# Turning x of the state-space part by DMA transposes instead of TensorE, in a two-block model kernel

## Chip, cores and metric

One core of a Trainium2 chip. The metric is the device time of one execution in microseconds (us); the median of three runs of the kernel before is 1522.9 us (1522.6 to 1524.46).

## What is computed

256 tokens of width 1024 go through two layers of a first block and two layers of a second block, all in fp32. The change touches the state-space mixer of the first block:

```python
xbc = jax.nn.silu(causal_depthwise_conv(xbc, conv_w, conv_b))
xs, bm, cm = jnp.split(xbc, [SSD_INNER, SSD_INNER + SSD_GROUPS * SSD_STATE], axis=-1)
dt = jax.nn.softplus(dt_raw + dt_bias)
a = -jnp.exp(a_log)
y = ssd_chunked(xs, dt, a, bm, cm) + d_skip[:, None] * xs
y = y.reshape(bsz, s, SSD_INNER) * jax.nn.silu(z)
```

Inside `ssd_chunked`, tokens come in two chunks of 128. A chunk needs x * dt as rows of tokens, against a decayed lower-triangular product of C and B. The first chunk also leaves a state, B times (x * dt * decay to the end), which the second chunk reads through C. There are four groups of 512 channels (8 heads of 64), called x0 to x3 here.

## The kernel before, in words

**Weights are a stream of chunks.** One chunk is 128 x 2048 fp32 values (1 MB). Chunks 0 to 47 of a layer are the input projection: tile i is chunks 2i and 2i+1, in the order B, C, x0, k0, v0, x1, z0, q0, x2, z1, q2, x3, z2, q4, z3, gs0, gs1, k1, v1, q1, q3, q5, ga0, ga1. Each chunk passes four engines. SyncE loads it (`load`, L605 to L608). ScalarE rounds it to a high part (the "high split", L1187). VectorE subtracts to a low part (the "low split", in the `tt` helper, L1712). TensorE then multiplies high by high, low by high and high by low (L678 to L680; L931 to L933 for B, C and x). Each of the three buffers (raw, high, low) holds three chunks: load c waits for the low split of c-3, the high split of c for the products of c-3, the products of c for the low split of c.

**Slots.** Every engine runs its own loop over c, with a fixed order by hand: first the chunk's split or load, then the other work whose slot is c. TensorE does the other work of slot c in `before(l, c)`, ahead of the products of chunk c. ScalarE and VectorE run about two chunks ahead of TensorE, and SyncE further ahead.

**A group of x.** With i the tile of x_g (2, 5, 8, 11 for g = 0 to 3):

- Slots 2i+4 to 2i+6: VectorE and ScalarE form the convolution in `conv`, channels on partitions; ScalarE's silu (L1280, slot 2i+6) ends it.
- Slot 2i+5, TensorE (L767 to L776): eight 128 x 128 turns of `conv` into PSUM banks 4 and 5.
- Slot 2i+6, TensorE (L789): two row products, which spread the decay rows `DR[0]`; slot 2i+8: the same for `DR[1]`. SyncE brings the rows (`load_rows`, L567 to L575). For g = 1 to 3 it does so in slots 2i+6 and 2i+8. For g = 0 it brings both in slot 13, behind load 13.
- Slot 2i+7, VectorE: five operations of 128 x 512 on the turned x in PSUM: y = D * x (two), x * dt (two, `xdt`), x * dt * decay (`xds`). This is the x block.
- Slot 2i+7, TensorE (L795): the state product into bank 6. ScalarE copies it in slot 2i+8 (L1342).
- Slots 2i+9 and 2i+10, TensorE: eight products per token chunk with `xdt` (L802), then the off product with the state (L807).
- Later slots: VectorE adds, gates and scales y. y is then turned too: GpSimd lays its fp32 words apart into 16-bit halves (L1676), SyncE issues a transposing DMA (`turn_y`, L586 to L595, slot 2i+16, behind the load), GpSimd puts the halves together (L1679), ScalarE and VectorE split y into high and low in slot 2i+16. q and k go the same way (`turn_qk`, L577 to L584; L1669; the merge on ScalarE).

GpSimd's program for this part is one list in order: for n = 0 to 3, halves of q/k tile n, halves of y_n, merge of y_n. All transposes and loads stand in SyncE's one queue, and SyncE waits in order.

The quoted lines are the rows' place in SyncE's loop:

```python
load(l * CHUNKS1 + c, c % RING, l * BLOCKS1 + c, 0, CH)
turn_qk(l, c)
turn_y(l, c)
turn_p(l, c)
...
            if c == (13 if g == 0 else 2 * i + 6 + 2 * t):
                load_rows(l, g, t)
```

Of the kernel before, what the change touches and what calls it, by code (L numbers as in the profile page):

```python
# [18 lines left out]
U16 = mybir.dt.uint16  # L19
# [4 lines left out]
P = 128  # L24
# [119 lines left out]
def build(nc, stream, pars, const1, const2, onehot, relb, final_g, ple_g, w_x, out, rev):  # L144
    ctx = ExitStack()
    with ctx:
# [63 lines left out]
        def words(name, at_col, shape):  # L210
# [41 lines left out]
        y_back = [words("y_turned0", Q_AT + 1024, [2 * T * 512])[:, :], words("y_turned1", Q_AT + 1024, [2 * T * 512])[:, :],  # L252
                  early("y_turned2", 0, 20, 2 * T * 512, U16)[:, :], early("y_turned3", 0, 20, 2 * T * 512, U16)[:, :]]
        pT = E0[:, 1152:1536]
# [118 lines left out]
        xt_ps = signal("xt_ps", GROUPS)  # L373
# [4 lines left out]
        words_split = signal("words_split", 8 + GROUPS)  # L378
        words_turned = [signal("words_turned0", 16 * 6), signal("words_turned1", 16 * 6)]
# [62 lines left out]
        xdt_ready = signal("xdt_ready", GROUPS)  # L442
# [15 lines left out]
        xds_ready = signal("xds_ready", GROUPS)  # L458
# [69 lines left out]
        QK_TURN, Y_TURN = (0, 2, 4, 6, 8, 9, 10, 11), (1, 3, 5, 7)  # L528
        QK_MERGE = (14, 24, 30, 34, 46, 47, 48, 49)
        CONV_AT = 4  # L530
        Y_HIGH, Y_LOW = 16, 16
# [30 lines left out]
        def _(sp):  # L562
# [14 lines left out]
            def turn_qk(l, c):  # L577

                for n, at_c in enumerate(QK_SPLIT):
                    m = QK_TURN[n]  # L580
                    if c == at_c + 3:
                        sp.wait_ge(words_split.sem, words_split.at(l, m + 1))
                        sp.dma_start_transpose(qk_turn[n].rearrange("p (m r) -> p m r", r=P), qk_half[n])\
                            .then_inc(words_turned[m % 2].sem, 16)  # L584

            def turn_y(l, c):  # L586

                for g, i in enumerate(XT):
                    m = Y_TURN[g]
                    if c == 2 * i + 16:  # L590
                        if g == 2:
                            sp.wait_ge(xt_ps.sem, xt_ps.at(l, GROUPS))
                        sp.wait_ge(words_split.sem, words_split.at(l, m + 1))
                        sp.dma_start_transpose(y_back[g].rearrange("p (m r) -> p m r", r=P), y_half[g])\
                            .then_inc(words_turned[m % 2].sem, 16)  # L595
# [26 lines left out]
            for l in range(L):  # L622
                for c in range(1, 70):
                    if l or c > 1:
                        load(l * CHUNKS1 + c, c % RING, l * BLOCKS1 + c, 0, CH)
                    turn_qk(l, c)
                    turn_y(l, c)
                    turn_p(l, c)
                    if l == 0 and c == 2:
                        sp.dma_start(con[:, K_TRI:N_CONST1], const1[:, K_TRI:N_CONST1]).then_inc(masks_loaded, 16)  # L630
                    for g, i in enumerate(XT):
                        for t in range(T):
                            if c == (13 if g == 0 else 2 * i + 6 + 2 * t):
                                load_rows(l, g, t)
# [41 lines left out]
        def _(pe):  # L676
# [40 lines left out]
            def before(l, c):  # L717
# [47 lines left out]
                for g, i in enumerate(XT):  # L765
                    if c == 2 * i + 5:
                        pe.wait_ge(conv_act.sem, conv_act.at(l, 3 + g))  # L767
                        if g == 0:
                            pe.wait_ge(btok_out.sem, btok_out.at(l, 1))
                            pe.wait_ge(cumt_out.sem, cumt_out.at(l, 1))  # L770
                        else:
                            pe.wait_ge(ssd_y.sem, ssd_y.at(l, 2 * g))
                        for t in range(T):
                            for j in range(4):
                                last = turn(ps[:, 4 + t, tok(j)], conv[:, j, tok(t)])
                        last.then_inc(xt_ps.sem, 1)  # L776
                    for t, at_c in ((0, 2 * i + 6), (1, 2 * i + 8)):
                        if c == at_c:

                            if t == 1:  # L780
                                pe.wait_ge(state_out.sem, state_out.at(l, g + 1))
# [10 lines left out]
                    if c == 2 * i + 7:  # L792
                        pe.wait_ge(xds_ready.sem, xds_ready.at(l, g + 1))
                        pe.wait_ge(ssd_exp.sem, ssd_exp.at(l, 2 * g + 1))
                        nc.tensor.matmul(ps[:, 6, :], btok[:, g, :], xds, start=True, stop=True).then_inc(state_ps.sem, 1)  # L795
                for g, i in enumerate(XT):
                    for t, at_c in ((0, 2 * i + 9), (1, 2 * i + 10)):
                        if c == at_c:
                            pe.wait_ge(ssd_m.sem, ssd_m.at(l, 2 * g + t + 1))
                            pe.wait_ge(xdt_ready.sem, xdt_ready.at(l, g + 1))  # L800
# [4 lines left out]
                    if c == 2 * i + 10:  # L805
                        pe.wait_ge(ssd_exp.sem, ssd_exp.at(l, 2 * g + 2))
                        nc.tensor.matmul(ps[:, 7, :], BC[:, 4 + g, tok(1)], state, start=True, stop=True).then_inc(off_ps.sem, 1)  # L807
# [368 lines left out]
        def _(act):  # L1176
# [32 lines left out]
            for l in range(L):  # L1209
# [40 lines left out]
                for c in range(4, CHUNKS1):  # L1250
# [13 lines left out]
                    for n, i in enumerate((0, 1) + XT):  # L1264
                        if c == 2 * i + 5:
                            act.wait_ge(xbc_out.sem, xbc_out.at(l, n + 1))
                            if n > 2:
                                act.wait_ge(xt_ps.sem, xt_ps.at(l, n - 2))
# [55 lines left out]
                    for n in range(8):  # L1324
                        if c == QK_MERGE[n]:
                            m = QK_TURN[n]
                            act.wait_ge(words_turned[m % 2].sem, words_turned[m % 2].at(l, 16 * (m // 2 + 1)))
# [9 lines left out]
                    for g, i in enumerate(XT):  # L1337
                        if c == 2 * i + 8:
                            act.wait_ge(state_ps.sem, state_ps.at(l, g + 1))
                            if g:  # L1340
                                act.wait_ge(off_ps.sem, off_ps.at(l, g))
                            nc.scalar.activation(state, ps[:, 6, :], ACT.Copy).then_inc(state_out.sem, 1)  # L1342
                        for t, at_c in ((0, 2 * i + 7), (1, 2 * i + 9)):
                            if c == at_c:
# [7 lines left out]
                                ins.then_inc(ssd_exp.sem, 1)  # L1352
                        if c == 2 * i + 13:
# [3 lines left out]
                            if g == 2:  # L1357
                                act.wait_ge(words_turned[0].sem, words_turned[0].at(l, 16 * 3))
# [5 lines left out]
                        if c == 2 * i + Y_HIGH:  # L1364
# [257 lines left out]
        def _(pool):  # L1622
# [6 lines left out]
            for l in range(L):  # L1629
# [25 lines left out]
                for n in range(8):  # L1655
                    if n == 4:
                        lay_apart(0)
                        put_together(0)
                        lay_apart(1)
                    if n >= 5:  # L1660
                        put_together(n - 4)
                    if 5 <= n < 7:
                        lay_apart(n - 3)
                    pool.wait_ge(roped.sem, roped.at(l, n + 1))
                    if n == 4:
# [5 lines left out]
                    if n < GROUPS:  # L1671
                        g, m = n, Y_TURN[n]
                        pool.wait_ge(y_scaled.sem, y_scaled.at(l, g + 1))
                        if g == 2:
                            pool.wait_ge(qk_out.sem, qk_out.at(l, 3))
                        nc.gpsimd.tensor_copy(y_half[g].rearrange("p (h n) -> p h n", h=2),  # L1676
                                              words_of(Y[g % 2]).rearrange("p n h -> p h n")).then_inc(words_split.sem, 1)
                        pool.wait_ge(words_turned[m % 2].sem, words_turned[m % 2].at(l, 16 * (m // 2 + 1)))
                        nc.gpsimd.tensor_copy(words_of(Y[g % 2]).rearrange("p n h -> p h n"),  # L1679
                                              y_back[g].rearrange("p (h m) -> p h m", h=2)).then_inc(y_whole.sem, 1)  # L1680
# [27 lines left out]
        def _(dve):  # L1708
# [103 lines left out]
            for l in range(L):  # L1812
# [50 lines left out]
                for c in range(4, CHUNKS1):  # L1863
# [67 lines left out]
                    for g, i in enumerate(XT):  # L1931
# [5 lines left out]
                        if c == 2 * i + 7:  # L1937
                            dve.wait_ge(xt_ps.sem, xt_ps.at(l, g + 1))
                            if g:
                                dve.wait_ge(yd_ps.sem, yd_ps.at(l, 2 * g))  # L1940
                            for t in range(T):
                                tt(heads(y[:, t, :]), heads(ps[:, 4 + t, :]),
                                   bc(par[:, C_DS + g * HPG:C_DS + (g + 1) * HPG].unsqueeze(2), HPG, HD), ALU.mult)
                                ins = tt(heads(xdt[:, t, :]), heads(ps[:, 4 + t, :]),
                                         bc(dt[:, t * HEADS + g * HPG:t * HEADS + (g + 1) * HPG].unsqueeze(2), HPG, HD), ALU.mult)
                            ins.then_inc(xdt_ready.sem, 1)
                            if g:
                                dve.wait_ge(state_ps.sem, state_ps.at(l, g))
                            else:
                                dve.wait_ge(decays.sem, decays.at(l, 1))  # L1950
                                chain.then(dve, tt(dt_out, dt[:, 0:HEADS], dec_out, ALU.mult))
                            tt(heads(xds), heads(ps[:, 4, :]), bc(dt_out[:, g * HPG:(g + 1) * HPG].unsqueeze(2), HPG, HD), ALU.mult)\
                                .then_inc(xds_ready.sem, 1)
                        for t, at_c in ((0, 2 * i + 8), (1, 2 * i + 10)):
                            if c == at_c:
# [3 lines left out]
                                    .then_inc(ssd_m.sem, 1)  # L1959
                        if c == 2 * i + 12:  # L1960
# [12 lines left out]
                    for g, i in enumerate(XT):  # L1973
                        if c == 2 * i + Y_LOW:
# [436 lines left out]
```

## Time and profile before

| | |
|---|---|
| median of three runs | 1522.9 us (1522.6 to 1524.46) |
| the profiled execution | 1522.75 us, span 1520.9 us |
| TensorE busy | 1511.7 us, 99% |
| VectorE busy | 1039.8 us, 68% |
| ScalarE busy | 926.7 us, 61% |
| GpSimd busy | 182.1 us, 12% |
| granted TensorE clock | 1.00 |

The span runs from the first to the last instruction of the program; the device time is 1.85 us longer. Busy time of an engine leaves out its waits. A row of a timeline gives start, length, engine, line, operation, tiles and count, and in brackets how long the engine had been idle and what ended that. A row of a window (rows 4) gives its start and end, its length, the busy time and instructions of PE, PEld, DVE, ACT and POOL, the granted clock, the DMA engines' share and GB/s. "DMA to landing" is the time from an issue to its landing. PE is TensorE, PEld its weight loads, DVE VectorE, ACT ScalarE, POOL GpSimd, SPq SyncE's queue.

### The profile page before, as it was taken

The numbers are of one execution on the slowest core, as the hardware profiler recorded it, in microseconds if no ns is written. First come the engines' busy times: TensorE is split into PE (matmuls) and PEld (weight loads), VectorE is DVE, ScalarE is ACT, GpSimd is POOL, SyncE is SP. The second block draws the span as 40 slices with busy tenths as digits, with TensorE's granted clock in tenths as the row PEclk, the third lists the DMA queues.
The fourth block names the chain that finished last, engine by engine and source line by source line (L and its number), as shares of the span: only waits on it lengthen the run. The fifth ranks groups of instructions, "written<-read, shape, count | busy, mean of one in ns | idle before, by whom it ended". The sixth has DMA issues, their size and how long they took to land.

```text
span 1520.9 us, 19048 instructions
## 1 busy us (share of the span) xinstructions
PE 1511.7 (99%) x7644; PEld 1278.7 (84%) x7644; DVE 1039.8 (68%) x1326; ACT 926.7 (61%) x1119; POOL 182.1 (12%) x115
## 2 busy tenths in 40 slices
PE   9999999999999999999999999999999999999998
PEld 9888888888888888988888888888888888888887
DVE  6978876756665554888886776665545676677665
ACT  6776786574365553757777565436555555666564
POOL 2001121422000100001102332100010020002000
PEclk9999999999999999999999999999999999999999
DMA  8455666875457674555557685437757584447541
GB/s 297 168 159 168 193 193 189 206 210 165 171 204 217 191 236 172 186 153 189 170 178 203 184 228 184 164 139 244 221 171 250 214 259 163 150 152 242 175 152 65
DMA packets 132400, 288.10 MB, mean 189 GB/s; under 512 B 97079, under 2 KB 98008, under 8 KB 101848
## 3 DMA queue, kind: packets, MB, share of 16 engines
q1 hardware_dynamic: 131208, 284.44, 58.6%
q10 hardware_dynamic: 1104, 2.43, 0.5%
q8 instruction: 61, 1.00, 0.3%
q14 instruction: 27, 0.22, 0.0%
HBM read 261.69 MB, written 1.84 MB: 173 GB/s over the span
## 4 chain that ended last, share of the span: by engine, by line
PE 93%; DVE 5%; ACT 1%; issue 1%; DMA 0%; SPq 0%; ACTq 0%; DVEq 0%
PE ps L678 25%; PE ps L680 25%; PE ps L679 25%; PE ps L683 2%; PE ps L931 2%; PE ps L932 2%; PE ps L933 2%; DVE w_low L1712 2%; PE ps L802 2%; PE ps L817 1%; DVE conv L1798 1%; PE ps L819 1%; ACT w_high L1187 1%; PE ps L789 0%; PE ps L807 0%
## 5 line engine op out<-in xcount | busy, mean ns | idle before, releaser
L1712 DVE TENSOR_TENSOR w_low<-w_raw,w_high 128x2048 fp32r<-128x2048 f32 (+2 forms) x251 | 575.1, 2292 | 369.1 <-ACT w_high L1187 301.8
L678 PE MATMUL ps<-w_high,u_high 128*128 128x512 f32 x1376 | 547.4, 398 | 0.5 <-DVE w_low L1712 0.5
L680 PE MATMUL ps<-w_high,u_low 128*128 128x512 f32 x1376 | 536.8, 390 | 0.0
L679 PE MATMUL ps<-w_low,u_high 128*128 128x512 f32 x1376 | 536.0, 390 | 0.0
L1187 ACT ACTIVATE w_high<-w_raw 128x2048 fp32r<-128x2048 f32 (+1 forms) x196 | 369.2, 1884 | 259.3 <-PE ps L680 245.3
L678 PEld LDWEIGHTS ps<-w_high,u_high 128*128 128x128 f32 x1376 | 258.5, 188 | 55.4 <-issue 2.4
L680 PEld LDWEIGHTS ps<-w_high,u_low 128*128 128x128 f32 x1376 | 258.2, 188 | 55.0
L679 PEld LDWEIGHTS ps<-w_low,u_high 128*128 128x128 f32 x1376 | 258.7, 188 | 53.9 <-issue 2.4
L678 PE MATMUL ps<-w_high,b_high 128*128 128x512 f32 x384 | 151.6, 395 | 0.0
L680 PE MATMUL ps<-w_high,b_low 128*128 128x512 f32 x384 | 149.7, 390 | 0.0
L679 PE MATMUL ps<-w_low,b_high 128*128 128x512 f32 x384 | 149.5, 389 | 0.0
L1436 ACT ACTIVATE w_high<-w_raw 128x2048 fp32r<-128x2048 f32 x50 | 95.3, 1911 | 45.8 <-PE ps L680 45.6
L931 PE MATMUL ps<-u_high,w_high 128*128 128x256 f32 x384 | 112.0, 292 | 0.4 <-DVE u_low L1712 0.3
L932 PE MATMUL ps<-u_low,w_high 128*128 128x256 f32 x384 | 108.6, 283 | 0.0
L933 PE MATMUL ps<-u_high,w_low 128*128 128x256 f32 x384 | 108.6, 283 | 0.0
L1712 DVE TENSOR_TENSOR scratch<-scratch 128x128 f32<-128x128 f32 (+3 forms) x156 | 68.1, 469 | 34.5 <-ACT scratch L1379 27.1
L680 PEld LDWEIGHTS ps<-w_high,b_low 128*128 128x128 f32 x384 | 72.1, 188 | 15.4
L678 PEld LDWEIGHTS ps<-w_high,b_high 128*128 128x128 f32 x384 | 72.1, 188 | 14.3
L679 PEld LDWEIGHTS ps<-w_low,b_high 128*128 128x128 f32 x384 | 72.2, 188 | 14.3
L931 PEld LDWEIGHTS ps<-u_high,w_high 128*128 128x128 f32 x384 | 73.6, 192 | 2.7 <-issue 2.0
L932 PEld LDWEIGHTS ps<-u_low,w_high 128*128 128x128 f32 x384 | 73.6, 192 | 1.7 <-issue 1.4
L933 PEld LDWEIGHTS ps<-u_high,w_low 128*128 128x128 f32 x384 | 73.6, 192 | 0.0
(244 smaller groups left out, 1524.6 us busy)
## 6 DMA issues: line engine op xcount, KB each, us to landing
w_raw<-in_stream SPq DMA_DIRECT2D x238, 1024.0 KB, 4.9
w_raw<-in_stream SPq DMA_DIRECT2D x12, 512.0 KB, 4.1
par<-in_pars SPq DMA_DIRECT2D x4, 269.0 KB, 5.8
h<-in_x SPq DMA_DIRECT2D x4, 256.0 KB, 5.1
ple_gain<-in_ple_g ACTq DMA_DIRECT2D x2, 512.0 KB, 5.0
out<-h SPq DMA_DIRECT2D x4, 256.0 KB, 2.0
scratch<-in_const SPq DMA_DIRECT2D x1, 768.0 KB, 7.2
rev<-scratch ACTq DMA_DIRECT2D x1, 768.0 KB, 4.1
```

Source lines behind the costliest of these rows:

```text
L678: nc.tensor.matmul(o, hi, whi, start=start, stop=False, **kw)
L679: nc.tensor.matmul(o, hi, wlo, start=False, stop=False, **kw)
L680: return nc.tensor.matmul(o, lo, whi, start=False, stop=stop, **kw)
L683: return nc.tensor.transpose(o, i, ident)
L802: last = nc.tensor.matmul(ps[:, 4 + t, e * HD:(e + 1) * HD], EM[t][:, e, :], xdt[:, t, e * HD:(e + 1) * HD], start=True, stop=True)
L817: nc.tensor.matmul(ps[:, 4 + g // 2, (g % 2) * S:(g % 2 + 1) * S], qT[:, g, hh, tok(1)], kT[:, hh, :], start=True, stop=True)
L931: nc.tensor.matmul(o, WH[:, slot, w], uH[:, kk, :], start=first, stop=False, skip_group_check=True)
L932: nc.tensor.matmul(o, WH[:, slot, w], uL[:, kk, :], start=False, stop=False, skip_group_check=True)
L933: last = nc.tensor.matmul(o, WL[:, slot, w], uH[:, kk, :], start=False, stop=kk == KD - 1, skip_group_check=True)
L1187: nc.scalar.activation(WH[:, c % RING, 0:n], W[:, c % RING, 0:n], ACT.Copy).then_inc(high_ready, 1)
L1436: nc.scalar.activation(WH[:, n % RING, :], W[:, n % RING, :], ACT.Copy).then_inc(high_ready, 1)
L1712: return nc.vector.tensor_tensor(out=o, in0=a, in1=b, op=op)
```

## The change

x of each group is no longer turned on TensorE. GpSimd copies `conv` into halves in two pieces (`split_x`), SyncE issues one transposing DMA at the head of slot 2i+9, in front of the load (`turn_x`), and GpSimd puts the halves together into `xdt` (`merge_x`). GpSimd's list gets a new order. VectorE's x block waits for the merge; it reads `xdt` in SBUF instead of PSUM, in another order, with x * dt in place at the end, and stands behind the decay operations of its slot. The state product moves from slot 2i+7 to 2i+8, to bank 5; its copy on ScalarE moves from 2i+8 to 2i+10. The second row product waits for the first exponential instead of the state copy. `turn_y` moves from slot 2i+16 to 2i+17, ScalarE's and VectorE's splits of y from 2i+16 to 2i+17 and 2i+18 (but 2i+16 for the last group), one merge of q from slot 30 to 31. Some buffers move. The core of the diff:

```diff
+            def turn_x(l, c):
+                for g, i in enumerate(XT):
+                    m = X_TURN[g]
+                    if c == 2 * i + 9:
+                        sp.wait_ge(words_split.sem, words_split.at(l, m + 1))
+                        sp.dma_start_transpose(x_back.rearrange("p (m r) -> p m r", r=P),
+                                               x_half.rearrange("p h t j n -> p (h t j n)")).then_inc(words_turned[m % 3].sem, 16)
...
-                    if c == 2 * i + 16:
+                    if c == 2 * i + 17:
...
                 for c in range(1, 70):
+                    turn_x(l, c)
                     if l or c > 1:
                         load(l * CHUNKS1 + c, c % RING, l * BLOCKS1 + c, 0, CH)
...
-                    if c == 2 * i + 5:
-                        pe.wait_ge(conv_act.sem, conv_act.at(l, 3 + g))
...
-                        for t in range(T):
-                            for j in range(4):
-                                last = turn(ps[:, 4 + t, tok(j)], conv[:, j, tok(t)])
-                        last.then_inc(xt_ps.sem, 1)
...
-                    if c == 2 * i + 7:
-                        pe.wait_ge(xds_ready.sem, xds_ready.at(l, g + 1))
-                        pe.wait_ge(ssd_exp.sem, ssd_exp.at(l, 2 * g + 1))
-                        nc.tensor.matmul(ps[:, 6, :], btok[:, g, :], xds, start=True, stop=True).then_inc(state_ps.sem, 1)
+                        nc.tensor.matmul(ps[:, 5, :], btok[:, g, :], xds, start=True, stop=True).then_inc(state_ps.sem, 1)
...
+                def split_x(g):
+                    pool.wait_ge(conv_act.sem, conv_act.at(l, 3 + g))
+                    for t in range(T):
+                        ins = nc.gpsimd.tensor_copy(x_half[:, :, t], conv[:, :, tok(t)].bitcast(U16).rearrange("p j (n h) -> p h j n", h=2))
+                    ins.then_inc(words_split.sem, 1)
+                def merge_x(g):
+                    m = X_TURN[g]
+                    pool.wait_ge(words_turned[m % 3].sem, words_turned[m % 3].at(l, 16 * (m // 3 + 1)))
+                    if g:
+                        pool.wait_ge(yd_ps.sem, yd_ps.at(l, 2 * g))
+                    nc.gpsimd.tensor_copy(words_of(xdt).rearrange("p n h -> p h n"),
+                                          x_back.rearrange("p (h m) -> p h m", h=2)).then_inc(x_whole.sem, 1)
...
+                for g in range(GROUPS):
+                    split_x(g)
+                    merge_x(g)
+                    if g == 0:
+                        split_qk(0)
+                    if g:
+                        split_y(g - 1)
+                        merge_y(g - 1)
+                        split_qk(g)
+                split_y(3)
+                merge_y(3)
...
+                        if c == 2 * i + X_AT:
+                            dve.wait_ge(x_whole.sem, x_whole.at(l, g + 1))
+                            if g >= 2:
+                                dve.wait_ge(y_ready.sem, y_ready.at(l, 2 * g - 2))
...
+                            for t in range(T):
+                                tt(heads(y[:, t, :]), heads(xdt[:, t, :]),
+                                   bc(par[:, C_DS + g * HPG:C_DS + (g + 1) * HPG].unsqueeze(2), HPG, HD), ALU.mult)
+                            tt(heads(xds), heads(xdt[:, 0, :]), bc(dt_out[:, g * HPG:(g + 1) * HPG].unsqueeze(2), HPG, HD), ALU.mult)\
+                                .then_inc(x_ready.sem, 1)
+                            for t in range(T):
+                                ins = tt(heads(xdt[:, t, :]), heads(xdt[:, t, :]),
+                                         bc(dt[:, t * HEADS + g * HPG:t * HEADS + (g + 1) * HPG].unsqueeze(2), HPG, HD), ALU.mult)
+                            ins.then_inc(x_ready.sem, 1)
```

## Rows read from the trace of the kernel before

**Rows 1.** The page, part 1: busy time, share and instructions of each engine.
```profile
PE 1511.7 (99%) x7644; PEld 1278.7 (84%) x7644; DVE 1039.8 (68%) x1326; ACT 926.7 (61%) x1119; POOL 182.1 (12%) x115
```

**Rows 2.** The waits of TensorE: total, times, longest, in us; the longest one.
```profile
PE ps L995 <- DVE small L1810: 1.1, 1, 1.1
```

**Rows 3.** Timeline of TensorE around the turns of x1.
```profile
108.20 0.39 PE L679 MATMUL ps<-w_low,u_high 128*128 128x512 f32 x1
108.42 0.39 PE L680 MATMUL ps<-w_high,u_low 128*128 128x512 f32 x1
...
109.76 0.40 PE L679 MATMUL ps<-w_low,u_high 128*128 128x512 f32 x1
```

**Rows 4.** Load 13 and the rows of group 0: issue, landing, queue traffic, first use.
```profile
67.35 0.33 SPq L608 DMA_DIRECT2D w_raw<-in_stream  x1
67.80 1.53 SPq L575 DMA_DIRECT2D decay_rows<-cum_rows  x2
...
DMA to landing us min/median/max: 4.9/4.9/4.9
...
72.00:73.00 1.00, 1.00 (x6) 0.83 (x5) 1.00 (x2) 0.00 (x0) 0.00 (x0) 1.00 0.02 5
...
74.50 0.63 PE L789 MATMUL ps<-decay_rows,steps_r 128*128 128x512 f32 x2
```

**Rows 5.** Timeline: VectorE's low split and ScalarE's silu of x0.
```profile
65.04 2.28 DVE L1712 TENSOR_TENSOR w_low<-w_raw,w_high 128x2048 fp32r<-128x2048 f32 x1
65.15 1.06 ACT L1280 ACTIVATE conv<-conv 128x1024 f32<-128x1024 f32 x1 [3.39 <-DVE conv L1798]
```

**Rows 6.** GpSimd's copies beside VectorE (timeline), and its copies of 1024 halves (min/median/max ns).
```profile
204.42 1.90 POOL L1676 COPY y_halves<-scratch 128x2048 uint16<-128x2048 uint16 x1 [32.65 <-ACT scratch L1333]
213.20 3.93 POOL L1669 COPY qk_halves<-scratch 128x2048 uint16<-128x2048 uint16 x1
...
212.91 2.46 DVE L1712 TENSOR_TENSOR w_low<-w_raw,w_high 128x2048 fp32r<-128x2048 f32 x1 [2.59 <-ACT w_high L1187]
...
L1688 POOL COPY act_halves<-scratch x22: 1042/1042/1044, 442.4 to 1144.2; 128x1024 uint16<-128x1024 uint16 x22
```

**Rows 7.** A y turn's issue, the load behind it, and landing of all qk turns.
```profile
206.39 1.95 SPq L594 DMA_TRANSPOSE y_turned<-y_halves  x1
...
DMA to landing us min/median/max: 5.6/5.6/5.6
...
DMA to landing us min/median/max: 4.2/7.3/9.1
```

**Rows 8.** Timeline of layer 2: low split of chunk 10, row product of group 0.
```profile
660.91 2.28 DVE L1712 TENSOR_TENSOR w_low<-w_raw,w_high 128x2048 fp32r<-128x2048 f32 x1
...
670.40 0.63 PE L789 MATMUL ps<-decay_rows,steps_r 128*128 128x512 f32 x2
```

**Rows 9.** Timeline of ScalarE: the high split of chunk 31.
```profile
204.55 1.98 ACT L1187 ACTIVATE w_high<-w_raw 128x2048 fp32r<-128x2048 f32 x1
```

**Rows 10.** Groups by form: x * dt on VectorE (us busy, mean ns, idle before).
```profile
L1712 DVE TENSOR_TENSOR xdt<-ps,small 128x512 f32<-128x512 f32 x16 | 10.9, 679 | 0.0
```

**Rows 11.** Timeline of GpSimd: the merge behind the y turn of rows 7.
```profile
210.75 2.54 POOL L1679 COPY scratch<-y_turned 128x2048 uint16<-128x2048 uint16 x1 [4.43 <-DMA y_turned<-y_halves]
```

**Rows 12.** Timeline of group 3: silu of x3, first product of chunk 30.
```profile
187.18 1.06 ACT L1280 ACTIVATE conv<-conv 128x1024 f32<-128x1024 f32 x1 [2.18 <-DVE conv L1798]
...
208.70 0.39 PE L678 MATMUL ps<-w_high,u_high 128*128 128x512 f32 x1
```

**Rows 13.** Timeline: low split and first product of chunk 39.
```profile
257.64 2.28 DVE L1712 TENSOR_TENSOR w_low<-w_raw,w_high 128x2048 fp32r<-128x2048 f32 x1
...
266.18 0.39 PE L678 MATMUL ps<-w_high,u_high 128*128 128x512 f32 x1
```

**Rows 14.** Timeline of TensorE at the start: idle products, in two stretches.
```profile
1.12 2.93 PE L995 MATMUL ps<-scratch 128*128 128x128 f32 x12 [1.12 <-DVE small L1810]
...
5.26 2.18 PE L995 MATMUL ps<-scratch 128*128 128x128 f32 x16
```

More of the change, by code:

```diff
@@ L251, in build @@
                   words("y_halves2", E_AT, [2 * T * 512])[:, :], words("y_halves3", BTOK_AT, [2 * T * 512])[:, :]]
-        y_back = [words("y_turned0", Q_AT + 1024, [2 * T * 512])[:, :], words("y_turned1", Q_AT + 1024, [2 * T * 512])[:, :],
+        y_back = [words("y_turned0", Q_AT + 2048, [2 * T * 512])[:, :], words("y_turned1", Q_AT + 2048, [2 * T * 512])[:, :],
                   early("y_turned2", 0, 20, 2 * T * 512, U16)[:, :], early("y_turned3", 0, 20, 2 * T * 512, U16)[:, :]]
+        x_half = words("x_halves", Q_AT + 1024, [2, T, 4, P])[:, :, :, :, :]
+        x_back = early("x_turned", 0, 20, 2 * T * 512, U16)[:, :]
         pT = E0[:, 1152:1536]
@@ L377, in build @@
         off_ps = signal("off_ps", GROUPS)
-        words_split = signal("words_split", 8 + GROUPS)
-        words_turned = [signal("words_turned0", 16 * 6), signal("words_turned1", 16 * 6)]
+        words_split = signal("words_split", 8 + 2 * GROUPS)
+        words_turned = [signal(f"words_turned{i}", 16 * (5 + (i == 0))) for i in range(3)]
+        x_whole = signal("x_whole", GROUPS)
         y_whole = signal("y_whole", GROUPS)
@@ L1352, in _ @@
                                 ins.then_inc(ssd_exp.sem, 1)
+                        if c == 2 * i + 10:
+                            act.wait_ge(state_ps.sem, state_ps.at(l, g + 1))
+                            if g:
+                                act.wait_ge(off_ps.sem, off_ps.at(l, g))
+                            nc.scalar.activation(state, ps[:, 5, :], ACT.Copy).then_inc(state_out.sem, 1)
                         if c == 2 * i + 13:
@@ L1670, in _ @@
                                           words_of(ev[QK[n][2]]).rearrange("p n h -> p h n")).then_inc(words_split.sem, 1)
[L1671 to L1680, printed above, removed]
+                for g in range(GROUPS):
+                    split_x(g)
+                    merge_x(g)
+                    if g == 0:
+                        split_qk(0)
+                    if g:
+                        split_y(g - 1)
[3 more added lines that the diff above has]
+                merge_y(3)
+                lay_apart(0)
+                put_together(0)
+                lay_apart(1)
+                split_qk(4)
+                for n in (5, 6):
+                    put_together(n - 4)
+                    lay_apart(n - 3)
+                    split_qk(n)
+                put_together(3)
+                split_qk(7)
                 for n in range(4, 7):
@@ L1936, in heads @@
                             return a.rearrange("p (e d) -> p e d", e=HPG)
[L1937 to L1953, printed above, removed]
                         for t, at_c in ((0, 2 * i + 8), (1, 2 * i + 10)):
@@ L1959, in _ @@
                                     .then_inc(ssd_m.sem, 1)
+                        if c == 2 * i + X_AT:
+                            dve.wait_ge(x_whole.sem, x_whole.at(l, g + 1))
+                            if g >= 2:
+                                dve.wait_ge(y_ready.sem, y_ready.at(l, 2 * g - 2))
+                            if g:
+                                dve.wait_ge(state_ps.sem, state_ps.at(l, g))
+                            else:
+                                dve.wait_ge(decays.sem, decays.at(l, 1))
+                                chain.then(dve, tt(dt_out, dt[:, 0:HEADS], dec_out, ALU.mult))
+                            for t in range(T):
[7 more added lines that the diff above has]
+                            ins.then_inc(x_ready.sem, 1)
                         if c == 2 * i + 12:
```

76 lines of the change are left out of this document (41 added, 35 removed).

## Prediction

> **What bounds the kernel now.** I read the profile's page first: TensorE is busy 1511.7 of 1520.9 us [rows 1], so only work taken from TensorE, or a wait put in front of it, can move the end. TensorE's own waits come next: in the whole run the longest is 1.1 us, at the start [rows 2]. VectorE (68%), ScalarE (61%) and GpSimd (12%) all wait for each other or for TensorE. So each removed TensorE instruction pays in full, and every other engine costs nothing until its result comes later than TensorE asks for it. The question is therefore which of the moved results become late.
>
> **What leaves TensorE.** Eight turns of x per group, four groups, two layers: 64. In front of chunk 15 the products start every 0.226 us (108.20, 108.42); then come the eight turns, and the second product of the chunk starts at 109.76 [rows 3]. Without turns it would start at 108.42 + 2 x 0.226 = 108.87. So a group of turns costs 0.89 us, and eight groups 7.1 us. That is the whole possible gain. The state product and the row products keep their form; the state product moves one slot on, behind row products, and I cost that at nothing (TensorE does the same work, in the bank that the turns no longer use).
>
> **What SyncE's queue gets.** Turn_x stands in front of the weight load of slot 2i+9. For group 0 that is load 13, and behind load 13, in the same slot, SyncE issues the two transfers of decay rows of group 0. TensorE multiplies those rows just before chunk 10. This is the one place where something on TensorE's path stands behind the new wait, so I work it out. Before: load 13 is issued at 67.35 and the rows from 67.80 on; the load lands 4.9 us after issue, at 72.2; between 72.00 and 73.00 the queues move only 5 GB/s, so the small rows are in by about 72.7, 0.5 behind the load; TensorE takes them at 74.50 and did not wait; its granted clock is 1.00, the 2.4 GHz level [rows 4].
>
> After: (1) the silu of x0 ends at 65.15 + 1.06 = 66.21, but VectorE is in a 128x2048 low split from 65.04 to 67.32 [rows 5]. GpSimd's copy of halves reads SBUF as that split does. The trace shows what then happens: at 213.20 such a copy took 3.93 us beside a low split that ran to 215.37, where the same form takes 1.90 at 204.42 [rows 6]; it was held until the split ended. Held, the copy of x starts at 67.32; not held it would start at 66.2, and the sum would be 2.2 us lower over both layers. I take it as held, by that row. (The Trainium skill, "SBUF — State Buffer", Who interferes with whom, speaks against this change in the same way: a VectorE instruction with two SBUF inputs and a GpSimd instruction that reads SBUF shut each other out for a whole instruction, and an input in PSUM does not; the trace agrees, and the x block, which reads PSUM today, becomes such an instruction.) (2) Two copies of 1024 halves; a GpSimd copy of that size took 1.04 us [rows 6]: 67.32 + 2.08 = 69.40. The access is more broken than in that row, so 2.1 is the lower bound and 3.9 (the held copy) the upper. (3) SyncE needs 1.95 us to issue a turn of this size (206.39), and a load right behind such a turn landed 5.6 us after its issue instead of 4.9 [rows 7]: 69.40 + 1.95 + 5.6 = 76.95. (4) The rows 0.5 later: 77.5. TensorE, without turns, is there at 74.50 - 0.89 = 73.6 and waits 3.9 us; the row products start 3.0 us later than now. Layer 2 has the same pattern: low split until 663.19, so rows at 663.19 + 2.08 + 1.95 + 5.6 + 0.5 = 673.3 against 670.40 [rows 8]: 2.9 us later. In group 0 the gain of the turns is swallowed by the wait; it is not subtracted again.
>
> For groups 1 to 3 the rows go out in slots 2i+6 and 2i+8, in front of turn_x, and stay early. Loads 19, 25 and 31 stand behind a turn too. For load 31 the halves are ready at 193.8 (worked out below), so it lands at 193.8 + 1.95 + 5.6 = 201.4; ScalarE's high split of chunk 31 starts at 204.55 today [rows 9], so 3 us of cover are left. Behind them a high split, a low split and then TensorE would be late, us for us.
>
> **What VectorE and GpSimd get.** The five operations of the x block read SBUF instead of PSUM: 0.68 us each before, one every 0.60 [rows 10], and I take the same for SBUF; 0.4 us more per block would be covered as long as the block itself is in time. But the block now waits for halves, turn and merge. The closest case is group 3 [rows 12]: silu ends 187.18 + 1.06 = 188.24, TensorE is by then 3.0 - 2 x 0.89 = 1.2 late, so 189.4; two copies and one low split between them, 2.08 + 2.28: 193.8; a merge began 4.4 after its turn was issued and took 2.54 [rows 11]: 198.2, 200.7; GpSimd goes straight into the y halves and holds the port 1.90: 202.6; five operations 3.1: 205.7; low split of chunk 30, 2.29: 208.0. TensorE starts chunk 30 at 208.70 + 3.0 - 3 x 0.89 = 209.0. It is 1.0 us early. The same sum gives 1.8 for group 2 and 3.3 for group 1. So I take nothing here, and keep it as a rival. GpSimd's new 8 x (2.1 + 2.5) us are free until that point. ScalarE's state copy moves two slots on; a slot of ScalarE runs some two chunks ahead of TensorE's, which hides it. The y turn moves a slot on and ScalarE's and VectorE's y splits one and two slots; y is first multiplied after slot 48, so nothing is taken for that. The last y turn falls behind load 39; its landing 3 us later pushes the low split of chunk 39, which ends at 259.93 today and is wanted at 266.18 [rows 13]; 6 us in hand.
>
> **The sum.** +3.0 and +2.9 in group 0 of the two layers, -6 x 0.89 = -5.3 in the others: +0.6 us. The profiled execution took 1522.75 us, of which 1520.9 is span and 1.85 lies around it; it stands 0.15 below the median 1522.9. So 1522.75 + 0.6 = 1523.4. A measurement of this kernel tells a change from none at about 0.2%, 3 us; this is no change.
>
> **Rivals.**
>
> *Rows less late (faster).* GpSimd's copy isn't held, the turn issues in 1.8, and the load behind it lands in its own 4.9: 66.21 + 2.08 + 1.8 + 4.9 + 0.3 = 75.3, 0.8 late instead of 3.0. Twice 0.8 less 5.3: -3.7, 1519.1. Against it: the held copy, and the one load behind a turn.
>
> *The wait isn't there (faster).* If the rows pass the load and the turn, or land before TensorE asks, the whole 7.1 comes: 1515.7. Against it: the rows landed after the load before, as their issue order says.
>
> *VectorE's x block late (slower).* If the turn takes 7.3 us, as the median qk turn does [rows 7], issued behind a load, or GpSimd's copies are held once more, the chain of group 3 is 3 us longer. It decides from 1.0 us on (group 3), 1.8 (group 2). Group 2 then stops TensorE 1.2 us; that makes TensorE 1.2 later at group 3, which loses 0.8. Two layers: +4.0, 1527.4. For it: the margins are small and GpSimd often runs where VectorE wants its port. Against it: no load is in flight when turn_x goes out.
>
> *The clock falls in the wait (slower).* TensorE has never been idle longer than 1.1 us here, so no row shows what 3.9 us do. At the start 12 idle products took 2.93 us (0.244 each), and 16 of the same form 2.18 (0.136) from 5.26 on [rows 14]: the pace of an array that has not been working. If it falls back to that pace for as long as at the start, 1.12 to 5.26, it loses 4.1 x (1 - 0.136/0.244) = 1.8 per layer: 0.6 + 3.6 = +4.2, 1527.0. (The Trainium skill, "TensorE: Matmul & The Clock Gate", Part 1, says that an idle array falls to 1.2 GHz and has to work to get back; no run here shows a fall after a wait.)
>
> That the change doesn't do what it says I exclude: all 64 turns are gone from TensorE's program.
>
> **Chances.** Main case 0.42; rows less late 0.15; no wait 0.12; x block late 0.18; clock 0.13. The main case lies within 0.2% (1519.9 to 1525.9), also when the copies take their upper bound in one layer (+1.8). Faster by over 0.2%: the two fast cases, 0.27. Within: 0.42. Slower: the other two, 0.31. Cases of both signs hold much, so the range takes in 1519.1 and 1527.4 with some room, and leaves out the full gain: 1518.5 to 1528.5. The main case's own range is 1521.5 to 1525.5.
>
> **What would show it.** No turns of x on TensorE. One idle gap of TensorE of 3 to 4 us in front of the row products of group 0, ended by a transfer, once per layer, at about 73.6 and 669.5, and hardly any other. Chunk 15 starting without a break. GpSimd's first copy of halves beginning at the end of a low split, not at the end of the silu. The granted clock at 1.00 behind the gap. I am wrong if that gap is under 1 us or missing; if TensorE waits for a low split of chunks 24 or 30; or if products behind the gap come at twice 0.226 us.

## The result, and the profile after

The changed kernel takes 1528.56 us (median of 7 runs, 1527.47 to 1530.85) against 1522.65 us before (7 runs, 1522.52 to 1524.5): ratio 1.0038, 95% interval 1.0026 to 1.0050. It is slower by 0.38%, more than the 0.2% that a measurement here can tell from nothing. The profiled execution took 1530.85 us, the longest of the seven.

The page, busy time and chain:

```profile
PE 1511.3 (99%) x7580; PEld 1277.2 (84%) x7580; DVE 1067.7 (70%) x1326; ACT 927.0 (61%) x1119; POOL 240.1 (16%) x139
...
PE 80%; DVE 15%; ACT 2%; issue 1%; DMA 1%; SPq 0%; POOL 0%; ACTq 0%; DVEq 0%
```

TensorE has 64 instructions fewer than in [rows 1], yet is busy for as long. So time was lost inside its instructions too, not only between them. Its waits (us in all, times, longest):

```profile
PE ps L790 <- DMA decay_rows<-cum_rows: 7.7, 2, 4.1
PE ps L690 <- DVE w_low L1756: 1.5, 3, 0.6
```

The longest was 1.1 before [rows 2]. The first row is the wait of group 0 for its decay rows, once per layer. In the second, two of the three are the low split of chunk 30, 0.45 and 0.57 us; the third, 0.49 in the second block, is there before too.

Group 0 in layer 1, timeline (start, length, instruction), and how long the loads took from issue to landing:

```profile
65.29 2.28 DVE L1756 TENSOR_TENSOR w_low<-w_raw,w_high 128x2048 fp32r<-128x2048 f32 x1
...
66.53 2.92 POOL L1668 COPY x_halves<-conv 128x1024 uint16<-128x1024 uint16 x2 [37.91 <-ACT conv L1288]
...
69.48 1.97 SPq L594 DMA_TRANSPOSE x_turned<-x_halves  x1
71.50 1.07 SPq L619 DMA_DIRECT2D w_raw<-in_stream  x1
72.68 1.53 SPq L577 DMA_DIRECT2D decay_rows<-cum_rows  x2
...
DMA to landing us min/median/max: 6.0/6.3/6.6
...
78.00 1.19 PE L790 MATMUL ps<-decay_rows,steps_r 128*128 128x512 f32 x2 [4.10 <-DMA decay_rows<-cum_rows]
```

Read it downwards. Two copies of 1.04 us would take 2.1; the pair took 2.92, because the first was held beside the low split. The turn goes out at 69.48, load 13 at 71.50 (landing 6.0 later, 77.48), the rows behind it, and TensorE gets them at 78.00. The last row also shows 1.19 us for a pair that took 0.63 before [rows 8]. The windows say why (columns: window, length, busy PE, PEld, DVE, ACT, POOL with instructions, granted clock, DMA share, GB/s):

```profile
74.00:76.00 2.00, 0.00 (x0) 0.00 (x0) 0.00 (x0) 0.00 (x0) 2.00 (x1) 1.00 0.87 348
76.00:78.00 2.00, 0.00 (x1) 0.03 (x1) 1.55 (x4) 0.00 (x0) 0.38 (x1) 0.94 0.94 320
78.00:80.00 2.00, 2.00 (x7) 1.81 (x8) 2.00 (x6) 0.77 (x4) 0.00 (x0) 0.50 0.72 303
80.00:82.00 2.00, 2.00 (x15) 2.00 (x14) 1.18 (x7) 2.00 (x7) 0.72 (x1) 0.71 0.06 25
82.00:84.00 2.00, 2.00 (x19) 2.00 (x18) 0.77 (x1) 2.00 (x3) 1.17 (x1) 1.00 0.00 0
674.00:676.00 2.00, 0.00 (x0) 0.00 (x0) 1.05 (x3) 0.00 (x0) 0.89 (x1) 0.77 1.04 381
676.00:678.00 2.00, 1.92 (x7) 1.75 (x8) 2.00 (x4) 0.69 (x3) 0.00 (x0) 0.50 0.91 377
678.00:680.00 2.00, 2.00 (x11) 2.00 (x11) 1.69 (x9) 2.00 (x7) 0.22 (x1) 0.50 0.06 25
680.00:682.00 2.00, 2.00 (x12) 2.00 (x11) 0.69 (x1) 2.00 (x3) 1.68 (x1) 0.53 0.00 0
...
1228.00:1230.00 2.00, 2.00 (x6) 1.59 (x5) 0.00 (x0) 2.00 (x3) 0.00 (x0) 0.51 0.74 213
1230.00:1232.00 2.00, 2.00 (x7) 1.52 (x7) 1.04 (x1) 2.00 (x3) 0.00 (x0) 0.64 0.75 315
```

TensorE stands still, and behind the standstill its clock is at 0.50, the 1.2 GHz level: 7 instructions in a window, then 15, then 19 once it is back at 1.00. A window of 2 us at clock k loses 2 x (1 - k): 1.7 us in layer 1 and up to 3.4 in layer 2. In layer 2 part of that falls into the wait, which ends at 676.08, so about 3 us are lost in work.

A third dip, 1.7 us near 1229, follows no long wait. What TensorE did in front of it, in the changed kernel and, below, at the same place of the kernel before:

```profile
1224.90 2.84 PE L1055 MATMUL ps<-scratch 33*128 33x384 f32 x8
...
1218.46 2.84 PE L1047 MATMUL ps<-scratch 33*128 33x384 f32 x8
```

These eight products work on 33 partitions instead of 128 and are the only ones of this form. In the changed kernel the clock falls right behind them. In the kernel before, and in the traces of all seven experiments, the same eight are followed by a clock of 1.00. So they mark a place where the clock can fall in one execution and not in another; that they bring it down is not shown.

**The account of the profiled execution.** Rows 4.10 + 3.57, low splits of chunk 30 0.45 + 0.57, less 64 turns at 0.113 (measured below), 7.2: +1.5. The whole is 1530.85 - 1522.75 = +8.1, so 6.6 us are left for the clock, where the windows give up to 1.7 + 3.4 + 1.7 = 6.8. The seven runs have a mean granted clock of 0.995 to 0.998, the median run 0.997, a loss of 4.6: 1522.65 + 1.5 + 4.6 = 1528.7, against 1528.56 measured. The agreement is partly luck: the third decimal of a mean clock leaves 0.8 us open either way, and the mean also counts a fall behind TensorE's last product, which costs nothing.

### The profile page after: what moved, and what is told of

It reads as the page before. It is cut to its first block, busy times and chain, and to the rows that moved or that the text cites. A ratio compares the mean times of both kernels' runs of the same rounds, so it can differ in the third digit from the quotient of the medians.

```text
span 1529.0 us, 18964 instructions
## 1 busy us (share of the span) xinstructions
PE 1511.3 (99%) x7580; PEld 1277.2 (84%) x7580; DVE 1067.7 (70%) x1326; ACT 927.0 (61%) x1119; POOL 240.1 (16%) x139
## 4 chain that ended last, share of the span: by engine, by line
PE 80%; DVE 15%; ACT 2%; issue 1%; DMA 1%; SPq 0%; POOL 0%; ACTq 0%; DVEq 0%
PE ps L690 22%; PE ps L692 22%; PE ps L691 22%; DVE w_low L1756 5%; DVE conv L1842 3%; DVE scratch L1756 2%; PE ps L695 2%; PE ps L939 2%; PE ps L940 2%; PE ps L941 2%; PE ps L825 1%; DVE b_low L2023 1%; PE ps L809 1%; ACT w_high L1195 1%; PE ps L827 1%
## 5 line engine op out<-in xcount | busy, mean ns | idle before, releaser
L1756 DVE TENSOR_TENSOR w_low<-w_raw,w_high 128x2048 fp32r<-128x2048 f32 (+2 forms) x251 | 582.8, 2322 | 339.7 <-ACT w_high L1195 269.4
L1756 DVE TENSOR_TENSOR scratch<-scratch 128x128 f32<-128x128 f32 (+3 forms) x156 | 74.6, 511 | 34.5 <-ACT scratch L1389 27.1
L1732 POOL COPY act_halves<-scratch 128x1024 uint16<-128x1024 uint16 x22 | 22.9, 1041 | 338.3 <-DVE scratch L1756 338.3
```

The source lines that it names most:

```text
L1732: nc.gpsimd.tensor_copy(act_half[j % 2][:, :].rearrange("p (h n) -> p h n", h=2), ac_words[j % 2].rearrange("p n h -> p h n")).then_inc(ac ...
L1756: return nc.vector.tensor_tensor(out=o, in0=a, in1=b, op=op)
```

## The experiments

My theory after the result had three parts: the decay rows, late behind the turn and the load, stop TensorE 4 us per layer; the standstill brings the clock down; the x block costs 0.5 us per layer at chunk 30. The rivals were that the x block is what really binds, and that the clock fell for another reason.

**1. The gain alone** (two_turns): the kernel before with 6 of 8 turns of x left out. The x block then works on data that are not x.

```diff
-                        for t in range(T):
-                            for j in range(4):
-                                last = turn(ps[:, 4 + t, tok(j)], conv[:, j, tok(t)])
-                        last.then_inc(xt_ps.sem, 1)
+                        turn(ps[:, 4, tok(0)], conv[:, 0, tok(0)])
+                        turn(ps[:, 5, tok(0)], conv[:, 0, tok(1)]).then_inc(xt_ps.sem, 1)
```

> The kernel before with 6 of the 8 turns of x in each group left out (the x block then works on data that are not x). It prices the gain alone. Theory: 48 turns of 0.111 us each lie on the path: 1522.65 - 5.3 = 1517.3. Rival (TensorE's time is given back behind each group, because VectorE or the loads are late): above 1519, with new gaps in TensorE.

Measured: 1517.45 us (1517.38 to 1518.53), ratio 0.9963 (0.9950 to 0.9975), no new wait. 5.42 / 48 = 0.113 us per turn, 0.90 per group, 7.2 for all 64. Every turn was on the path.

**2. The rows in front** (rows_first): the changed kernel, group 0's rows issued first in slot 13.

```diff
                 for c in range(1, 70):
+                    if c == 13:
+                        for t in range(T):
+                            load_rows(l, 0, t)
                     turn_x(l, c)
...
-                            if c == (13 if g == 0 else 2 * i + 6 + 2 * t):
+                            if g and c == 2 * i + 6 + 2 * t:
                                 load_rows(l, g, t)
```

> The changed kernel with the two transfers of group 0's decay rows issued at the head of slot 13, in front of turn_x, instead of behind load 13. Theory (the rows behind the turn and the load cost 4.10 and 3.57 us of TensorE wait, and the low clock behind them another 1.5 to 3 per layer): both gaps go, the granted clock stays at 1.00 behind chunk 9, and what is left is the gain of 64 turns, 7.1, less the waits for chunk 30's low split, 0.45 and 0.57: 1522.65 - 7.1 + 1.0 = 1516.6. Rival (the x block on VectorE and GpSimd is what binds; TensorE, being 4 us earlier, only meets it sooner, and the low splits of chunks 24, 29 and 30, in time by 0.26, 0.58 and 0.06 us now, become late by 2 us or more in each layer): 1520 to 1521, with gaps of 2 us in front of one of these chunks. Second rival (the half clock has nothing to do with the wait): half-clock stretches remain, about +1.5 each on 1516.6.

Measured: 1517.32 us (1516.12 to 1518.17), ratio 0.9959 (0.9947 to 0.9972). SyncE's queue, TensorE's longest waits for a split, and a window behind group 0:

```profile
67.30 1.53 SPq L577 DMA_DIRECT2D decay_rows<-cum_rows  x2
68.90 1.92 SPq L594 DMA_TRANSPOSE x_turned<-x_halves  x1
70.88 1.68 SPq L619 DMA_DIRECT2D w_raw<-in_stream  x2
...
PE ps L693 <- DVE w_low L1759: 1.2, 3, 0.5
...
74.00:76.00 2.00, 2.00 (x20) 2.00 (x18) 0.10 (x1) 2.00 (x9) 1.86 (x1) 1.00 1.05 438
```

Both waits for rows are gone, the clock is nowhere at half between the start and TensorE's last product, and the rows cost the turn nothing: they fill the 1.5 us in which SyncE would wait for GpSimd's copies. Eleven microseconds against the changed kernel come from the order of two transfers. The rival of a binding x block falls: its waits, at chunk 30, were 0.38 and 0.36 us, no longer than before, although TensorE came earlier. The median is 0.7 above the forecast.

**3. The standstill filled** (idle_filled): the changed kernel with 16 idle products where TensorE waits for the rows.

```diff
                             elif g == 0:
                                 pe.wait_ge(cb_masked.sem, cb_masked.at(l, 1))
+                                for _ in range(16):
+                                    nc.tensor.matmul(ps[:, 6, :], steps_r[:, :], uH[:, 0:2, :].rearrange("p k s -> p (k s)"),
+                                                     start=True, stop=True)
```

> The changed kernel with 16 idle products of the row product's size (one each 0.226 us, 3.6 us together) in front of group 0's row product, written to the bank that the row product then overwrites. The wait for the rows stays, but TensorE works through nearly all of it. Theory (the clock falls because TensorE stands still 4 us): the rows still come at about 78.0 and 676.1, no half-clock stretch follows, and the time is that of the changed kernel less its clock loss, 1528.56 less 3 to 4.5, so 1524 to 1525.5. Rival (the clock falls for another reason, such as power of what comes behind): 1528.5, and the stretches at half clock remain.

Measured: 1526.65 us (1525.87 to 1528.27, 10 runs), ratio 1.0025 (1.0015 to 1.0034): 1.9 below the changed kernel, where 3 to 4.5 were expected. The clock did stay:

```profile
78.00:80.00 2.00, 2.00 (x19) 2.00 (x19) 2.00 (x7) 2.00 (x9) 0.00 (x0) 1.00 0.62 262
...
PE ps L690 <- DVE w_low L1759: 2.5, 5, 0.8
```

19 instructions in the window that held 7. But the waits for low splits rose from 1.5 to 2.5 us, the two of chunk 30 to 0.80 each. TensorE comes sooner to chunk 30. Its low split stands behind the x block and comes sooner by less, so TensorE gives back 1.0 us of what the clock gave. That is not the whole of what is missing: of the 4.6 us of clock in the median run, 4.6 - 1.9 - 1.0 = 1.7 are unexplained. The two profiled executions (1530.85 and 1525.94, 6.6 us for the clock) leave 0.7.

**4. and 5. The same standstill without any change to x** (rows_late, rows_late_filled). The kernel before with the rows behind load 14 instead of 13:

```diff
-                            if c == (13 if g == 0 else 2 * i + 6 + 2 * t):
+                            if c == (14 if g == 0 else 2 * i + 6 + 2 * t):
```

> The kernel before with one edit: the two transfers of group 0's decay rows are issued behind load 14 instead of load 13. x is not touched. Load 14 is issued at 72.57 there, so the rows go out from 73.0 on and land about 4.5 us later, at 77.5 to 78; TensorE wants them at 74.50 and waits 3 to 3.5 us per layer. Theory (a wait of this length costs itself and the clock behind it): +6.5 for two waits and +3 to +4.5 for the clock, 1532 to 1534, with half-clock stretches right behind the waits. Rival (the clock fell in the changed kernel because of what x's transfers and copies do, not because of the wait): 1529, granted clock 1.00 throughout.

and the same with 12 idle products in front of the row product, as in experiment 3:

> The kernel before with group 0's decay rows behind load 14 (as in rows_late, 1532.19) and 12 idle products of the row product's size, 2.8 us, in front of the row product. Here no x block can soak up a delay. Theory (a standstill of 3 us costs 3.05 and 3.16 us itself and one stretch of half clock, 1.6, behind it): the delay of the rows stays and the half clock goes: 1532.19 - 2 x 1.6 = 1529.0, granted clock 1.00. Rival (the clock falls because the work behind is heavier, or the filled products cost as much as the clock does): 1532.

Measured: 1532.19 us (1531.99 to 1532.96), ratio 1.0059 (1.0047 to 1.0072), and 1529.11 us (1528.95 to 1530.54), ratio 1.0041 (1.0028 to 1.0054). The wait and the windows of rows_late:

```profile
PE ps L789 <- DMA decay_rows<-cum_rows: 6.2, 2, 3.2
...
78.00:80.00 2.00, 2.00 (x14) 1.96 (x13) 0.00 (x0) 1.70 (x7) 1.03 (x1) 0.72 0.00 0
80.00:82.00 2.00, 2.00 (x12) 2.00 (x11) 0.00 (x0) 2.00 (x3) 0.00 (x0) 0.50 0.00 0
82.00:84.00 2.00, 2.00 (x17) 2.00 (x17) 1.71 (x1) 1.42 (x3) 0.00 (x0) 0.93 0.00 0
```

and the same windows of rows_late_filled:

```profile
78.00:80.00 2.00, 2.00 (x17) 1.95 (x16) 0.00 (x0) 1.56 (x7) 1.20 (x1) 1.00 0.00 0
80.00:82.00 2.00, 2.00 (x19) 2.00 (x18) 0.00 (x0) 2.00 (x4) 0.00 (x0) 1.00 0.00 0
82.00:84.00 2.00, 2.00 (x19) 2.00 (x19) 1.57 (x1) 1.56 (x3) 0.00 (x0) 1.00 0.00 0
```

The row product comes as late in both: behind waits of 3.05 and 3.16 us in rows_late, and 3.15 and 3.04 us behind the start of the idle products in rows_late_filled. The difference, 3.08 us, is the clock, 1.5 per layer. (Each set against the kernel before that was measured beside it, 1522.87 and 1522.68, it is 9.3 - 6.4 = 2.9.) The windows say the same: 2 x (0.28 + 0.50 + 0.07) = 1.7. So the standstill brings the clock down, with no transfer or copy of x in the kernel, and work that has no use keeps it up.

**6. The turn behind the load** (turn_behind): the changed kernel with `turn_x(l, c)` moved from the head of the slot to its end, behind the load and the rows.

```diff
-                    turn_x(l, c)
                     if l or c > 1:
...
                                 load_rows(l, g, t)
+                    turn_x(l, c)
```

> The changed kernel with turn_x issued at the end of its slot, behind the load and behind the decay rows, instead of in front of the load. Theory: the rows of group 0 come in time, as in rows_first (1517.32), but the turn now goes out behind a load, takes SyncE about 5.3 us instead of 1.7 to 2.0 and lands 7 to 9 us after its issue instead of 4.3; the merge of x is 3 to 4 us later. Chunks 24, 29 and 30 had 0.37, 0.65 and 0.05 us in rows_first, so TensorE waits 2.5 to 3.5 us in front of chunk 29 or 30 in each layer and the low clock may follow: 1522 to 1526. Rival (the place of the turn is worth nothing for the time; only the rows matter): 1517.3.

Measured: 1540.35 us (1538.63 to 1542.2, 4 runs), ratio 1.0113 (1.0099 to 1.0127). Both forecasts missed by far. TensorE's waits, and the turn of x3:

```profile
PE ps L690 <- DVE w_low L1756: 13.2, 7, 2.3
PE ps L800 <- DVE scratch L1756: 4.4, 4, 1.9
...
201.07 5.64 SPq L594 DMA_TRANSPOSE x_turned<-x_halves  x1
...
DMA to landing us min/median/max: 7.8/7.8/7.8
```

The direction was right: the turn takes SyncE 5.64 us and lands 7.8 after its issue, where it took 1.76 and 4.3 in front of the load. I had missed three things. The turn also waits for the load in front of it, which waits for a low split: halves that were laid apart at 198.53 go out at 201.07. And I priced one late chunk per layer, where groups 1, 2 and 3 each stop TensorE, for the low split (2.28 us five times) and for the state product. And the clock falls at these waits too; its mean is 0.994 in the profiled execution, 1542.2 us. Not at all of them, though. Two of the five waits of 2.28 us:

```profile
126.28 1.12 PE L800 MATMUL ps<-scratch 128*128 128x512 f32 x2 [0.69 <-DVE scratch L1756]
129.69 0.79 PE L690 MATMUL ps<-w_high,u_high 128*128 128x512 f32 x1 [2.28 <-DVE w_low L1756]
...
779.55 0.50 PE L690 MATMUL ps<-w_high,u_high 128*128 128x512 f32 x1 [2.28 <-DVE w_low L1756]
```

The first has another wait close in front, with 1.1 us of work between, and its clock falls; so it is with three more. The wait at 779.55 stands alone, and the clock stays at 1.00 behind it.

**7. The x block cut in two** (block_split): rows_first with only `xds` in VectorE's slot 2i+7, and y and `xdt` at slot 2i+8.

```diff
                         if c == 2 * i + X_AT:
...
-                            if g >= 2:
-                                dve.wait_ge(y_ready.sem, y_ready.at(l, 2 * g - 2))
...
-                            for t in range(T):
-                                tt(heads(y[:, t, :]), heads(xdt[:, t, :]),
-                                   bc(par[:, C_DS + g * HPG:C_DS + (g + 1) * HPG].unsqueeze(2), HPG, HD), ALU.mult)
                             tt(heads(xds), heads(xdt[:, 0, :]), bc(dt_out[:, g * HPG:(g + 1) * HPG].unsqueeze(2), HPG, HD), ALU.mult)\
                                 .then_inc(x_ready.sem, 1)
+                        if c == 2 * i + X_AT + 1:
+                            if g >= 2:
+                                dve.wait_ge(y_ready.sem, y_ready.at(l, 2 * g - 2))
+                            for t in range(T):
+                                tt(heads(y[:, t, :]), heads(xdt[:, t, :]),
+                                   bc(par[:, C_DS + g * HPG:C_DS + (g + 1) * HPG].unsqueeze(2), HPG, HD), ALU.mult)
                             for t in range(T):
                                 ins = tt(heads(xdt[:, t, :]), heads(xdt[:, t, :]),
```

> rows_first (1517.32) with VectorE's x block cut in two: in slot 7 only the product that the state needs (xds); y = D x and xdt = x dt go to the end of slot 8, behind the low split of the next chunk. Theory (the low split of chunk 30 stops TensorE 0.38 and 0.36 us in rows_first because four operations and one held behind a GpSimd copy stand in front of it): it comes 3 to 4 us earlier, both gaps go, and xdt is still ready before chunk 31: 1516.4 to 1516.8. Rival (xdt becomes late in its place, TensorE waits in front of the products of chunk 31): 1517.5 to 1519. Second rival (0.7 us of the two gaps are all there is, and something else then holds the same chunk): 1517.3.

Measured: 1516.57 us (1515.63 to 1516.77), ratio 0.9957 (0.9944 to 0.9971). TensorE's waits for a low split are back to the one of the second block. VectorE stood free before the high split of chunk 30 was there, and the low split came in time although it was held beside the y halves (3.03 us instead of 2.28):

```profile
PE ps L693 <- DVE w_low L1759: 0.5, 1, 0.5
...
201.33 3.03 DVE L1759 TENSOR_TENSOR w_low<-w_raw,w_high 128x2048 fp32r<-128x2048 f32 x1 [0.86 <-ACT w_high L1198]
```

In layer 1 it was only just in time: it ended at 204.36, and TensorE's first product of chunk 30 started at 204.47. Both gaps are gone and none came in front of chunk 31. The medians of this version and rows_first differ by 0.75 us with ranges that overlap; the waits, not the times, show the step. This is the version that beats both kernels: 6.1 us under the kernel before, 12 under the changed one.

## Why the prediction came out as it did

The direction was left open, with "no change" the likeliest, and the time came to 5.2 us above the predicted 1523.4, at the very end of the range (1528.5, against 1528.56). That the range reached so far is due to the two slow rivals, 1527.0 and 1527.4, and some room, not to the likeliest case. Those rivals were each priced alone. What came is the likeliest case's waits with both on top: 0.6 forecast, plus a fall of the clock of 4.6 and late low splits of 1.0, makes 6.2 against 5.9 measured. Two of the three signs named for being wrong came: a wait for the low split of chunk 30, and products at half pace behind the gap. Point by point; times of the changed kernel's profile lie 0.26 us later from the first product on:

- **The turns.** Right: 0.89 per group forecast, 0.90 measured in experiment 1.
- **The rows of group 0.** Right in every link, to some tenths of a microsecond. Copies done 69.40 forecast, 69.45 measured; issue of the turn 1.95 and 1.97; the load behind it 5.6 and 5.98; rows 0.5 behind the load, 0.5; wait 3.9 and 4.10, in layer 2 3.57. The held copy showed as forecast.
- **The sum without the clock.** +0.6 was forecast, +1.5 is measured. The waits for rows come to 7.67 us, where 3.9 and 2.9 + 0.89 were forecast, 7.7; what was added is the 1.0 us for the low splits of chunk 30.
- **The clock.** This is the step that failed. "The granted clock at 1.00 behind the gap" was part of the likeliest case, and its fall a rival of 0.13. It fell in both layers: the rival's 3.6 us against a loss of 4.6 in the median run, part of which may be dips without a long wait. Its price came from the idle products at the start [rows 14] and was nearly right; its chance was too small. That no row showed a wait longer than 1.1 us was taken as a reason to give it little, where it only meant that the trace could not exclude it, while rows 14 did show an array that had not been working at half its pace. (The Trainium skill, "TensorE: Matmul & The Clock Gate", Part 1: an idle array falls to 1.2 GHz. The runs agree: 0.50 at or behind each wait of 3.05 to 4.10 us that nothing filled.)
- **The x block late.** The place was right (chunk 30, group 3), the margin of 1.0 us not: it was used up. My chain went from the merge to the y halves to the block. The trace shows what lay between:

```profile
198.69 2.50 POOL L1676 COPY xdt<-x_turned 128x2048 uint16<-128x2048 uint16 x1 [4.34 <-DMA x_turned<-x_halves]
...
197.56 3.86 DVE L2023 SCALAR_TENSOR_TENSOR b_low<-scratch,par,b_high 128x256 fp32r<-128x256 f32 x4
201.34 2.28 DVE L1756 TENSOR_TENSOR w_low<-w_raw,w_high 128x2048 fp32r<-128x2048 f32 x1
...
204.53 2.98 DVE L1756 TENSOR_TENSOR scratch<-xdt,par 128x512 f32<-128x512 f32 x2
...
211.57 0.50 PE L690 MATMUL ps<-w_high,u_high 128*128 128x512 f32 x1 [0.45 <-DVE w_low L1756]
```

VectorE's four small operations took 3.86 us because the last was held until GpSimd's merge ended at 201.19; only then came the low split of chunk 29, and only then the block, whose two first operations took 2.98 instead of 1.28 beside the y halves. I had counted GpSimd held by VectorE at the head of the chain, and not VectorE held by GpSimd behind the merge. (The Trainium skill, "SBUF — State Buffer", Who interferes with whom: the order of issue decides who blocks. Both orders are in this trace: GpSimd's copy at 66.53 was held by a low split, VectorE's operation by the merge.)
- **The full gain (no wait)** and **rows less late** did not come; the rows were 3.6 to 4.1 us late by TensorE's wait.

What stays open: why the low clock of layer 2 lasted twice as long as that of layer 1 in the profiled execution, and whether the eight products of 33 partitions brought it down near 1229. No run tries either.

## What to carry to other kernels

When a transfer that has to wait is put in front of a load, look at everything behind it in the same queue: here two small transfers behind the load cost 4 us of TensorE each layer, and sending them first, in time in which the queue waited anyway, turned a loss of 5.9 us into a gain of 5.5 (1517.32 against 1522.87). Count a new TensorE standstill of 3 to 4 us as itself plus 1.5 us or more for the clock, even where no earlier row shows the fall. Add up rivals that can come together: here two did, and the sum of both lay beyond each. When work moves from PSUM to SBUF, count holds between VectorE and GpSimd in both directions, and keep off the path what the path doesn't need: only one of the five operations had to come early.

## What the runs showed of the hardware

- Waits of 3.05 to 4.10 us brought half clock each time but where idle products filled them; the loss was 1.5 to 1.7 us, once about 3. Of five waits of 2.28 us in turn_behind, four brought half clock and one did not. Each of the four had another wait of 0.6 to 1.9 us in front, with 1.1 us of work between; the fifth stood alone.
- One dip of 1.7 us came without a long wait (changed kernel, near 1229). Of 14 runs of the kernel before beside the first experiments, eight lie at 1522.4 to 1522.9 us and six at 1524.1 to 1524.2; all six have a mean granted clock of 0.999, of the eight only one has. 0.001 of 1522 us is 1.5 us, so the six fit one dip each. No trace of one of the six was kept, and a mean of 0.999 alone proves no dip in the work: the profiled execution of idle_filled has it from a fall behind TensorE's last product (clock 0.60 from 1522 to 1524, TensorE at rest).
- A transposing transfer took SyncE 1.76 us to issue and landed after 4.3 with no load in front, against 5.64 and 7.8 right behind a load (one turn of x3 each; medians of all eight 1.79 and 4.3 against 5.42 and 8.4). With what waits on these turns, their place was worth 11.5 us per layer (1540.35 against 1517.32).
